# A two-layer hybrid trunk on one core: the order of the last work of layer 0 and the first of layer 1

## Chip, cores and metric

The kernel runs on one core of a Trainium2 chip. The metric is the device time of one execution in microseconds (us); of several runs the median is taken. The times before the change are 2558.21, 2558.35 and 2560.27 us.

## The reference, cut to what matters

Two layers, each applied to 512 latent tokens and 128 context tokens (640 rows, here five tiles of 128):

```python
h = rmsnorm(x, g_pre) * (1.0 + scale) + shift      # scale, shift per channel, one set per group
proj = h @ w_in                                     # columns of four mixers A, B, C, D
pa = proj[..., :N_A]                                # mixer A: q, k, v, gate z and the 16 columns a, b
...
y = jnp.sum(gates * br.astype(jnp.float32), axis=2).astype(x.dtype) @ p['w_out']
x = x + gate * rmsnorm(y, p['g_post'])
```

So between the layers the output projection of layer 0 gives y, y is normed and added to x, the new x is normed, scaled and shifted with layer 1's vectors, and multiplied with layer 1's w_in. Mixer A first needs its short convolution with a SiLU (on q, k, v), and from the columns a, b the decays of the delta rule.

## The kernel before, in words

The program is five instruction streams written by hand (TensorE, ScalarE, VectorE, GpSimd, and SyncE for DMA), each strictly in the order of its code, with semaphores between them. Every float32 product is made of three: each factor is split into a high part (a cast) and a low part (the difference), and hi*hi, hi*lo and lo*hi are summed in PSUM. A weight block is 128 columns of a matrix: `split_hi` on ScalarE casts it, `split_lo` on VectorE subtracts.

At the end of layer 0 the output is made in quarters of 256 columns: `out_quarter(q, t)` (line 1485) is 24 matmuls for quarter q of tile t. For each of the five tiles t a chain then goes through the engines:

- ScalarE `y_squares(t)` (line 2043): the sum of squares of the second half of y, once quarter 3 of the tile is there.
- VectorE `y_gated(t)`, GpSimd `y_power(t)` (a power of one column, line 488), VectorE `x_added(t)` (line 2806): the new x.
- ScalarE `x_squares(t)`, VectorE `x_mean(t)`, GpSimd `x_power(t)`, VectorE `x_normed(t)` (line 2817).
- TensorE `turn_tile(t)` (line 1492): eight transposes into PSUM; even tiles in the first 1024 columns of a PSUM region, odd tiles in the second.
- ScalarE `modulated_tile(t)` (line 2054): eight activations of 128 columns, scale and shift, PSUM to SBUF.
- VectorE `tile_split(t)` (line 2821): a cast to h_hi and a subtraction to h_lo; it counts `h_ready`.

Layer 1's first two projections don't wait for all tiles: `half_block(n, x)` (line 794) makes block n (0 or 1) for the columns of half x of the 640 tokens, 16 matmuls with the high weights and then 8 with the low ones, which wait for `lo_ready`. Half 0 needs tiles 0 to 2, half 1 all five. `ab_half(1, x)` (line 787) makes the columns a, b. TensorE's order at the boundary is: quarters (3,3), (2,4), turn 2, quarter (3,4), half_block(0,0), turn 3, half_block(1,0), turn 4, ab_half 0, half_block(0,1), ab_half 1, the fold of a and b (ten small matmuls, line 883, which wait for VectorE's copy `ab_row`), half_block(1,1), the sums of the decays (`gc_mm`, from line 891, which wait for `ab_v`), block 2 in whole (`unit(0, 0, 2)`, line 1093), and the transposes `A_front(0, 0)` (line 918), which wait until ScalarE has applied SiLU to the convolved q and k (`A_silu(0, 0, 2)`, line 1656, after `A_convolve(0, 1)` on VectorE).

VectorE's order in layer 1 begins with `A_convolve(0, 0)`, the copy `ab_row`, the low split of block 2 (`A_lo(2)`), the softplus and sigmoid steps on a, b (`ab_v`), a wait for `gc_mm`, and then `A_convolve(0, 1)` (lines 2383 to 2421). Lines 725, 728, 1562 and 2118 are helpers that record all matmuls, transposes, ScalarE copies and VectorE two-tensor operations, so a row is known by its tiles and its time.

Of the kernel before, what the change touches and what calls it, by code (L numbers as in the profile page):

```python
# [44 lines left out]
def program(nc, I, O):  # L45
# [3 lines left out]
    with ctx:  # L49
# [669 lines left out]
        def _(pe):  # L719
# [4 lines left out]
            def mm(out, l, r, start=True, stop=True):  # L724
                return T.matmul(out, l, r, start=start, stop=stop)  # L725
# [34 lines left out]
            for layer in range(DEPTH):  # L760
# [30 lines left out]
                        last = mm(M[0:32, at:at + HALF], ab_both[:, k, :], h_lo_v[:, k, of], False, k == KT - 1)  # L791
                    return last

                def half_block(n, x):

                    of = slice(HALF * x, HALF * x + HALF)
                    out = psum_a[n % 2][:, 512 * x:512 * x + HALF]
                    pe.wait_ge(hi_ready.sem, hi_ready.at(1, n + 1))
                    for k in range(KT):
                        mm(out, w_hi[:, n, k, :], h_hi_v[:, k, of], k == 0, False)  # L800
                        mm(out, w_hi[:, n, k, :], h_lo_v[:, k, of], False, False)
                    pe.wait_ge(lo_ready.sem, lo_ready.at(1, n + 1))
                    for k in range(KT):
                        last = mm(out, w_lo[:, n, k, :], h_hi_v[:, k, of], False, k == KT - 1)
                    return last

                if layer == 0:
                    pe.wait_ge(act_opening.sem, 1)

                    def rows(p):  # L810
                        pe.wait_ge(mod_in[p % MOD_SLOTS].sem, 2 * (p // MOD_SLOTS + 1) * 16)
                        if p >= 2:
                            pe.wait_ge(mod_ready.sem, mod_ready.at(0, p - 1))
                        out = mod_rows_at(p)
                        for k in range(KT):
                            g = 32 * (k % 4)
                            last = mm(out[g:g + 32, 0], cond[:, k, :], mod_slots[p % MOD_SLOTS][:, :, k, :], k < 4, k >= 4)
                        last.then_inc(mod_mm.sem, mod_mm.step)

                    def channels(p):  # L820
                        pe.wait_ge(mod_row.sem, mod_row.at(0, p + 1))
                        out = mod_rows_at(p)
                        mod_channels([out[:, 1, x, :] for x in range(2)])

                    def turned(k):
                        if k == 0:
                            pe.wait_ge(x_n.sem, x_n.at(0, 1))
                            pe.wait_ge(act_opening.sem, 2)
                        if k >= 2:
                            pe.wait_ge(ht_raw.sem, ht_raw.at(0, k - 1))  # L830
                        turn_input(k, psum_a[1] if k % 2 else M)

                    first_block = project(layer, 0, 0, 0, 0, KT, weights=False)

                    def piece(k):
                        if k == 0:
                            pe.wait_ge(hi_ready.sem, hi_ready.at(0, 1))
                            pe.wait_ge(lo_ready.sem, lo_ready.at(0, 1))
                        pe.wait_ge(h_ready.sem, h_ready.at(0, k + 1))
                        first_block(k)  # L840

                    rows(0)
                    rows(1)
                    channels(0)
                    rows(2)
                    channels(1)
                    turned(0)
                    turned(1)
                    rows(3)
                    channels(2)  # L850
                    turned(2)
                    rows(4)
                    channels(3)
                    turned(3)
                    piece(0)
                    rows(5)
                    channels(4)
                    turned(4)
                    piece(1)
                    rows(6)  # L860
                    channels(5)
                    turned(5)
                    piece(2)
                    rows(7)
                    channels(6)
                    turned(6)
                    piece(3)
                    channels(7)
                    turned(7)
                    for k in range(4, KT):  # L870
                        piece(k)
                    pe.wait_ge(ab_split.sem, ab_split.at(0, 1))
                    ab_half(0, 0)
                    ab_half(0, 1).then_inc(ab_mm.sem, ab_mm.step)
                    piece = project(0, 1, 1, 1, 1, 4)
                    piece(0)
                else:
                    pe.wait_ge(h_ready.sem, h_ready.at(1, TILES))
                    half_block(0, 1).then_inc(block_done.sem, block_done.step)
                    ab_half(1, 1).then_inc(ab_mm.sem, ab_mm.step)  # L880
                pe.wait_ge(ab_row.sem, ab_row.at(layer, 1))
                for t in range(TILES):
                    last = mm(M[:, AB_AT + 16 * t:AB_AT + 16 * t + 16], tmp640[0:32, 128 * t:128 * t + 128], fold_16[:, :])
                last.then_inc(ab_t.sem, ab_t.step)
                if layer:
                    half_block(1, 1).then_inc(block_done.sem, block_done.step)
                else:
                    piece(1)
                    piece(2)
                    piece(3)  # L890
                pe.wait_ge(ab_v.sem, ab_v.at(layer, 2))
                g = ab_s[:, 0:40]
                for d in range(2):
# [196 lines left out]
                        last = mm(at(1792, d), decTs[par][:, d, t, :], vn[:, d, :])  # L1090
                    last.then_inc(A_oa.sem, A_oa.step)

                unit(0, 0, 2)
                for u in range(3):
                    A_front(0, u)
                eighths(0, 3, 0, 2)
# [435 lines left out]
                if layer == 0:  # L1532
                    turn_tile(1)
                out_quarter(3, 3).then_inc(out_second.sem, out_second.step)
                out_quarter(2, 4).then_inc(block_done.sem, 2 * block_done.step)
                if layer == 0:
                    turn_tile(2)
                out_quarter(3, 4).then_inc(out_second.sem, out_second.step)
                if layer == 0:
                    pe.wait_ge(y_taken.sem, y_taken.at(0, 4))  # L1540
                    pe.wait_ge(h_ready.sem, h_ready.at(1, 3))
                    half_block(0, 0)
                    turn_tile(3)
                    half_block(1, 0)
                    turn_tile(4)
                    pe.wait_ge(ab_split.sem, ab_split.at(1, 1))
                    pe.wait_ge(ht_raw.sem, ht_raw.at(1, 4))
                    ab_half(1, 0)
# [3 lines left out]
        def _(act):  # L1552
# [21 lines left out]
            for layer in range(DEPTH):  # L1574
# [479 lines left out]
                def modulated_tile(t):  # L2054
                    g = int(t == 4)
                    act.wait_ge(mod_ready.sem, mod_ready.at(1, KT))
                    act.wait_ge(xt_mm.sem, xt_mm.at(1, t + 1))
                    A.drain()
                    for k in range(KT):
                        at = 1024 * (t % 2) + 128 * k  # L2060
                        last = A.activation(tile_f32[:, t, 128 * k:128 * k + 128], M[:, at:at + 128], ACT.Identity,
                                            scale=g_scale[:, k, g:g + 1], bias=mods[:, 1, k, g:g + 1])
                    last.then_inc(ht_raw.sem, ht_raw.step)
# [11 lines left out]
                if layer:  # L2075
                    for t in range(TILES):
                        y_squares(t)
                else:
                    y_squares(0)
                    y_squares(1)  # L2080
                    x_squares(0)
                    x_squares(1)
                    y_squares(2)
                    modulated_tile(0)
                    x_squares(2)
                    modulated_tile(1)
                    y_squares(3)
                    split_hi(1, 0, 0)
                    modulated_tile(2)
                    x_squares(3)  # L2090
                    y_squares(4)
                    split_hi(1, 1, 1)
                    x_squares(4)
                    modulated_tile(3)
                    modulated_tile(4)
# [3 lines left out]
        def _(dve):  # L2099
# [26 lines left out]
            def fence():  # L2126

                held(dve)
                dve.drain()  # L2129
# [38 lines left out]
            for layer in range(DEPTH):  # L2168
# [652 lines left out]
                def tile_split(t):  # L2821
# [4 lines left out]
                    fence()  # L2826
                    tt(lo, f, hi.bitcast(f32), ALU.subtract).then_inc(h_ready.sem, h_ready.step)

                out_lo(2)
                out_lo(3)  # L2830
                if layer == 0:
# [21 lines left out]
                else:  # L2853
# [14 lines left out]
                    tile_split(1)  # L2868
                    x_added(3)
                    tile_split(2)  # L2870
                    split_lo(1, 0, 0)
                    x_mean(3)
                    y_gated(4)
                    x_normed(3)
                    x_added(4)
                    split_lo(1, 1, 1)
                    x_mean(4)
                    tile_split(3)
                    x_normed(4)
                    tile_split(4)  # L2880


# [125 lines left out]
```

## Time and profile before

| what | us |
|---|---|
| median of 3 runs | 2558.35 |
| the profiled execution | 2561.4 |
| its span (first to last instruction) | 2559.8 |
| outside the span | 1.6 |
| TensorE matmul busy | 2458.2 (96%) |
| VectorE, ScalarE, GpSimd busy | 1335.8, 986.1, 321.4 |
| mean granted TensorE clock | 0.993 |

The span counts from the first instruction. PE is TensorE's matmul, DVE VectorE, ACT ScalarE, POOL GpSimd. In a timeline row stand the start, the time that the instruction or the run of instructions took, engine, line, operation, output and inputs, shapes, the count, and in brackets how long the engine had been idle before it and which engine ended that. Ends of pipelined instructions overlap the next start by a little. The granted clock is given as a share of 2.4 GHz, so 0.50 is 1.2 GHz.

### The profile page before, as it was taken

Reading aid. Unit: us, or ns where it says so; the run is one execution under the profiler, and the core shown is the slowest. Engines: PE = TensorE matmul, PEld = TensorE weight load, DVE = VectorE, ACT = ScalarE, POOL = GpSimd, SP = SyncE. Lnnn points to the kernel's source line nnn. Section 1 sums busy time; section 2 is a strip of 40 time slices with the busy share of each in tenths; the row PEclk is TensorE's granted clock in tenths of the full one; section 3 lists DMA queues with packets and bytes.
Section 4 is the critical chain, followed back from the end, with each engine's and each line's share of the span. In section 5 each row is a group of like instructions: output and inputs, shape, how many; then the busy total and the mean of one; then the engine's idle time right before and its main releaser. Section 6 shows DMA issues by size and latency. Waiting matters only on the chain. (4 is left out here: it accounts for less than half of the span.)

```text
span 2559.8 us, 56148 instructions
## 1 busy us (share of the span) xinstructions
PE 2458.2 (96%) x23072; PEld 2329.6 (91%) x23072; DVE 1335.8 (52%) x2343; ACT 986.1 (39%) x1869; POOL 321.4 (13%) x398
## 2 busy tenths in 40 slices
PE   6999899999999999999989998999999999999998
PEld 5889889999999999879988887899999999988898
DVE  5566653677334434653555666437773343356544
ACT  4555523333234324442355455323332443254322
POOL 1322210000011101200002222100000110011000
PEclk9999999999999999999989999999999999999999
DMA  7111023111343333214221110231113342222122
GB/s 266 45 32 39 31 62 121 43 50 43 107 112 90 87 108 90 70 48 146 91 75 37 39 39 23 91 107 34 50 51 89 83 97 77 85 68 69 50 101 83
DMA packets 55734, 193.86 MB, mean 76 GB/s; under 512 B 9080, under 2 KB 9246, under 8 KB 55376
## 3 DMA queue, kind: packets, MB, share of 16 engines
q1 hardware_dynamic: 40352, 147.34, 17.3%
q0 software_dynamic: 15152, 43.24, 6.3%
q8 instruction: 170, 2.79, 0.5%
q14 instruction: 60, 0.49, 0.1%
HBM read 177.97 MB, written 8.39 MB: 73 GB/s over the span
## 5 line engine op out<-in xcount | busy, mean ns | idle before, releaser
L725 PE MATMUL proj<-h_hi,w_hi 128*128 128x320 f32 x3072 | 748.4, 324 | 7.4 <-DVE h_lo L2118 4.0
L725 PE MATMUL proj<-h_lo,w_hi 128*128 128x320 f32 x3072 | 705.7, 310 | 0.0
L725 PE MATMUL proj<-h_hi,w_lo 128*128 128x320 f32 x3072 | 699.5, 310 | 1.6 <-issue 1.6
L2118 DVE TENSOR_TENSOR w_lo<-raw,w_hi 128x1024 fp32r<-128x1024 f32 x232 | 289.0, 1246 | 519.7 <-ACT w_hi L1562 519.3
L725 PEld LDWEIGHTS proj<-h_hi,w_hi 128*128 128x128 f32 x3072 | 504.0, 189 | 26.5 <-issue 7.6
L725 PEld LDWEIGHTS proj<-h_lo,w_hi 128*128 128x128 f32 x3072 | 517.0, 189 | 0.0
L725 PEld LDWEIGHTS proj<-h_hi,w_lo 128*128 128x128 f32 x3072 | 514.3, 188 | 1.7 <-issue 1.7
L725 PE MATMUL mix<-area 64*64 64x64 f32 (+7 forms) x8176 | 473.7, 238 | 27.4 <-DVE area L2335 12.0
L725 PEld LDWEIGHTS mix<-area 64*64 64x64 f32 (+4 forms) x8176 | 400.9, 141 | 87.8 <-issue 44.2
L1562 ACT ACTIVATE w_hi<-raw 128x1024 fp32r<-128x1024 f32 x232 | 245.6, 1059 | 585.3 <-PE proj L725 397.0
L1562 ACT ACTIVATE area<-mix 128x384 f32<-128x384 f32 (+8 forms) x422 | 186.8, 466 | 564.5 <-PE mix L725 414.8
L2118 DVE TENSOR_TENSOR area<-area 128x512 f32<-128x512 f32 (+6 forms) x236 | 161.7, 717 | 35.2 <-ACT merged L2040 15.3
L488 POOL TENSOR_TENSOR stat<-stat,neg_half 128x5 f32<-128x5 f32 (+2 forms) x40 | 50.6, 1265 | 756.9 <-DVE stat L2296 329.2
L728 PE MATMUL mix<-ident,area 128*128 128x128 f32 x748 | 113.2, 276 | 16.0 <-issue 7.1
L725 PE MATMUL mix<-y_hi,w_hi 128*128 128x320 f32 x512 | 120.9, 317 | 2.4 <-DVE merged L2118 1.7
L1562 ACT ACTIVATE area<-proj 128x128 f32<-128x128 f32 (+8 forms) x248 | 80.7, 392 | 106.9 <-PE proj L725 96.8
L725 PE MATMUL mix<-y_hi,w_lo 128*128 128x320 f32 x512 | 116.8, 309 | 0.0
L725 PE MATMUL mix<-y_lo,w_hi 128*128 128x320 f32 x512 | 116.7, 309 | 0.0
L728 PEld LDWEIGHTS mix<-ident,area 128*128 128x128 f32 x748 | 87.4, 141 | 28.1 <-issue 14.4
L1977 ACT ACTIVATE area<-mix,stat 128x640 f32<-128x640 f32 (+1 forms) x80 | 56.0, 705 | 103.1 <-DVE stat L2719 103.0
L725 PEld LDWEIGHTS mix<-y_hi,w_hi 128*128 128x128 f32 x512 | 84.1, 188 | 7.7 <-issue 5.2
L2118 DVE TENSOR_TENSOR area<-area,mix 128x384 f32<-128x384 f32 (+3 forms) x112 | 46.6, 455 | 77.1 <-ACT area L1562 77.1
(299 smaller groups left out, 2683.9 us busy)
## 6 DMA issues: line engine op xcount, KB each, us to landing
raw<-in_w_in SPq DMA_DIRECT2D x128, 512.0 KB, 3.5
raw<-in_w_mb SPq DMA_DIRECT2D x96, 512.0 KB, 3.5
raw<-in_w_mod POOLq DMA_DIRECT2D x32, 512.0 KB, 4.7
area<-in_bias POOLq DMA_DIRECT2D x64, 128.0 KB, 4.6
raw<-in_w_out SPq DMA_DIRECT2D x16, 512.0 KB, 3.4
out_x<-area SPq DMA_DIRECT2D x10, 512.0 KB, 2.6
merged<-in_w_mod SPq DMA_DIRECT2D x8, 512.0 KB, 11.4
area<-area POOLq DMA_DIRECT2D x64, 64.0 KB, 1.9
```

What stands on the lines that cost most here:

```text
L488: P.tensor_tensor(stat[:, at:at + cols], stat[:, at:at + cols], neg_half[:, 0:cols], ALU.pow).then_inc(done_sig.sem, done_sig.step)
L725: return T.matmul(out, l, r, start=start, stop=stop)
L728: return T.transpose(out, src, ident[:, :])
L1562: return A.activation(out, x, ACT.Copy, scale=scale)
L1977: last = A.activation(D_p[:, i % 2, j, cols], D_scores[j][:, cols], ACT.Exp, bias=stat[:, 2 * m + j:2 * m + j + 1], accum_out=stat[:, 16 + ...
L2118: return V.tensor_tensor(out, a_, b_, op)
```

## The change

On TensorE turn 2 moves ahead of quarter (2,4). Turn 4 moves into half_block(1,0), between its high and its low weights. half_block(1,1) moves ahead of the fold, and block 2, which came in one piece after the decay sums, is cut into eight pieces of six matmuls: one ahead of the fold, five behind it, two behind the decay sums. On ScalarE tile 2 is scaled ahead of the high split of block 0, and tile 4 is scaled for its first four activations only. On VectorE the low splits of blocks 0 and 1 move behind steps of tiles 3 and 4, and a new `modulated_half(4)` makes the other four scalings, straight from PSUM, ahead of `tile_split(4)`.

```diff
@@ TensorE @@
-                def half_block(n, x):
+                def half_block(n, x, before_lo=None):
 
                     of = slice(HALF * x, HALF * x + HALF)
                     out = psum_a[n % 2][:, 512 * x:512 * x + HALF]
...
                         mm(out, w_hi[:, n, k, :], h_lo_v[:, k, of], False, False)
+                    if before_lo:
+                        before_lo()
                     pe.wait_ge(lo_ready.sem, lo_ready.at(1, n + 1))
...
                     ab_half(1, 1).then_inc(ab_mm.sem, ab_mm.step)
+                    half_block(1, 1).then_inc(block_done.sem, block_done.step)
+                    piece = project(1, 2, 2, 2, 2, KT)
+                    piece(0)
                 pe.wait_ge(ab_row.sem, ab_row.at(layer, 1))
...
                 last.then_inc(ab_t.sem, ab_t.step)
-                if layer:
-                    half_block(1, 1).then_inc(block_done.sem, block_done.step)
-                else:
-                    piece(1)
-                    piece(2)
-                    piece(3)
+                for i in range(1, 6 if layer else 4):
+                    piece(i)
                 pe.wait_ge(ab_v.sem, ab_v.at(layer, 2))
...
-                unit(0, 0, 2)
+                if layer:
+                    piece(6)
+                    piece(7)
+                else:
+                    unit(0, 0, 2)
...
                 out_quarter(3, 3).then_inc(out_second.sem, out_second.step)
-                out_quarter(2, 4).then_inc(block_done.sem, 2 * block_done.step)
                 if layer == 0:
                     turn_tile(2)
+                out_quarter(2, 4).then_inc(block_done.sem, 2 * block_done.step)
                 out_quarter(3, 4).then_inc(out_second.sem, out_second.step)
...
                     turn_tile(3)
-                    half_block(1, 0)
-                    turn_tile(4)
+                    half_block(1, 0, lambda: turn_tile(4))
@@ ScalarE @@
-                    for k in range(KT):
+                    for k in range(KT // 2 if t == 4 else KT):
...
                     y_squares(3)
+                    modulated_tile(2)
                     split_hi(1, 0, 0)
-                    modulated_tile(2)
                     x_squares(3)
@@ VectorE @@
+                def modulated_half(t):
+                    dve.wait_ge(xt_mm.sem, xt_mm.at(1, t + 1))
+                    for k in range(KT // 2, KT):
+                        at = 1024 * (t % 2) + 128 * k
+                        V.tensor_scalar(tile_f32[:, t, 128 * k:128 * k + 128], M[:, at:at + 128], g_scale[:, k, 1:2], mods[:, 1, k, 1:2], ALU.mult, ALU.add)
+                    fence()
...
                     tile_split(2)
-                    split_lo(1, 0, 0)
                     x_mean(3)
                     y_gated(4)
+                    split_lo(1, 0, 0)
+                    x_added(4)
                     x_normed(3)
-                    x_added(4)
+                    x_mean(4)
+                    x_normed(4)
                     split_lo(1, 1, 1)
-                    x_mean(4)
                     tile_split(3)
-                    x_normed(4)
+                    modulated_half(4)
                     tile_split(4)
```

## Rows read from the trace of the kernel before

**Rows 1.** The page, part 1, and the table by stage at the boundary (its first line names the columns)

```profile
PE 2458.2 (96%) x23072; PEld 2329.6 (91%) x23072; DVE 1335.8 (52%) x2343; ACT 986.1 (39%) x1869; POOL 321.4 (13%) x398
...
core 0: us, PE busy (x) PEld busy (x) DVE busy (x) ACT busy (x) POOL busy (x), PEclk, DMA share, GB/s
...
1328.00:1330.00 2.00, 2.00 (x9) 2.00 (x9) 0.75 (x4) 1.13 (x2) 0.00 (x0) 0.50 0.11 43
...
1332.00:1334.00 2.00, 2.00 (x18) 2.00 (x17) 0.45 (x4) 1.47 (x4) 0.00 (x0) 1.00 0.00 0
```

**Rows 2.** The timeline of TensorE at the boundary

```profile
1287.26 0.28 PE L725 MATMUL proj<-w_hi,h_hi 128*128 128x256 f32 x1
...
1290.14 1.04 PE L728 MATMUL mix<-ident,area 128*128 128x128 f32 x8
...
1296.57 0.38 PE L725 MATMUL proj<-h_hi,w_hi 128*128 128x320 f32 x1 [2.53 <-issue]
...
1301.70 1.04 PE L728 MATMUL mix<-ident,area 128*128 128x128 f32 x8
...
1308.53 1.09 PE L728 MATMUL mix<-ident,area 128*128 128x128 f32 x8 [2.28 <-DVE area L2819]
...
1314.74 0.63 PE L725 MATMUL proj<-h_hi,w_hi 128*128 128x320 f32 x1 [2.80 <-DVE h_lo L2118]
...
1319.84 0.30 PE L725 MATMUL mix<-h_hi,ab_both 128*32 128x320 f32 x1
...
1324.40 1.91 PE L725 MATMUL mix<-fold,tmp 32*128 32x16 f32 x10 [2.06 <-DVE tmp L2394]
1326.24 0.64 PE L725 MATMUL proj<-h_hi,w_hi 128*128 128x320 f32 x1
...
1332.31 0.29 PE L725 MATMUL mix<-ab_s,tri 128*128 128x20 f32 x2
...
1333.35 0.54 PE L725 MATMUL proj<-h_hi,w_hi 128*128 128x320 f32 x2
...
1340.47 1.04 PE L728 MATMUL mix<-ident,area 128*128 128x128 f32 x8
```

**Rows 3.** The timeline of VectorE, same stretch

```profile
1286.72 0.75 DVE L2819 TENSOR_SCALAR area<-area,stat 128x1024 f32<-128x1024 f32 x1 [0.76 <-POOL stat L488]
...
1291.45 1.28 DVE L2809 SCALAR_TENSOR_TENSOR area<-area,stat 128x1024 f32<-128x1024 f32 x1
1294.48 0.69 DVE L2825 CAST h_hi<-merged 128x1024 fp32r<-128x1024 f32 x1 [1.74 <-ACT merged L2061]
1295.25 1.23 DVE L2118 TENSOR_TENSOR h_lo<-merged,h_hi 128x1024 fp32r<-128x1024 f32 x1
...
1297.65 0.68 DVE L2118 TENSOR_TENSOR area<-proj,area 128x512 f32<-128x512 f32 x1
...
1299.43 1.28 DVE L2809 SCALAR_TENSOR_TENSOR area<-area,stat 128x1024 f32<-128x1024 f32 x1 [0.24 <-POOL stat L488]
...
1324.28 1.20 DVE L2118 TENSOR_TENSOR w_lo<-raw,w_hi 128x1024 fp32r<-128x1024 f32 x1
...
1329.86 0.14 DVE L2408 SCALAR_TENSOR_TENSOR ab_s<-ab_s,exp_alog 128x40 f32<-128x40 f32 x1
```

**Rows 4.** The timeline of ScalarE, same stretch

```profile
1291.55 2.90 ACT L2061 ACTIVATE merged<-mix,mod,g_scale 128x128 f32<-128x128 f32 x8
1294.53 1.06 ACT L2051 ACTIVATE merged<-area 128x1024 f32<-128x1024 f32 x1
...
1295.59 0.58 ACT L2045 ACTIVATE merged<-proj 128x512 f32<-128x512 f32 x1
...
1338.14 1.27 ACT L1658 ACTIVATE area<-area 128x1282 f32<-128x1282 f32 x1
```

**Rows 5.** The timeline of GpSimd, the power of one column

```profile
1302.32 0.55 POOL L488 TENSOR_TENSOR stat<-stat,neg_half 128x1 f32<-128x1 f32 x1 [3.10 <-DVE stat L2815]
```

**Rows 6.** The timeline of TensorE in layer 0: the same fold after dense matmuls

```profile
52.27 1.28 PE L725 MATMUL mix<-fold,tmp 32*128 32x16 f32 x10
```

## The prediction

> **What bounds the kernel now.** I read the page first: TensorE is busy for 96% of the span, so a change pays only where it idles, or where its clock is down [rows 1]. I then read the timeline of TensorE for idle times of over 2 us. Four of them stand in the 44 us that the diff touches: 2.53, 2.28, 2.80 and 2.06 us, 9.67 together [rows 2]. The first has no named releaser, but VectorE's low split of tile 2 ends at 1295.25 + 1.23 = 1296.48, 0.09 before it ends [rows 3]. The others name x_normed(4), tile_split(4) and the copy ahead of the fold.
>
> The clock is the second loss. At 1328 the granted clock is 0.50, the 1.2 GHz level, though TensorE is busy throughout; at 1332 it is 1.00, 2.4 GHz [rows 1]. In matmuls: the 48 of block 2 take 1340.47 - 1333.35 = 7.12 us, 0.148 each, so 24 are worth 3.5. half_block(0,0) took 1301.70 - 1296.57 = 5.13, half_block(0,1) 1319.84 - 1314.74 = 5.10, half_block(1,1) 1332.31 - 1326.24 = 6.07 [rows 2]. Each came behind an idle time, and lost 1.6, 1.6 and 2.5. The 2.28 us ahead of turn 4 cost nothing of this kind: its eight transposes took 1.09, those of turn 2 behind dense matmuls 1.04 [rows 2]. A wait of over 2 us can cost its length and up to 2.6 us more, then, but needn't.
>
> Last I read VectorE, ScalarE and GpSimd in the same stretch, to rebuild their queues in the new order. Neither the transfers nor GpSimd end any of the four waits.
>
> **Tile 2.** Turn 2 now waits for x_normed(2), which ends at 1286.72 + 0.75 = 1287.47; before, quarter (2,4) started at 1287.26 [rows 2, 3]. With 0.06 to the first transpose, as at 1308.53, the quarters slip by 0.27: they end at 1294.3, not 1294.04 (1296.57 less the idle 2.53). Transposes take 1.04 and reach ScalarE 0.14 later, so modulated_tile(2) runs from 1288.7 to 1291.6 instead of from 1291.55 to 1294.45 [rows 2, 4]. The high split of block 0, now behind it, must wait for quarter (2,4) until 1291.3 anyway: nothing lost. VectorE is free after x_added(3), at 1291.45 + 1.28 = 1292.73, so tile_split(2), 2.0 us, ends at 1294.7 instead of 1296.48. half_block(0,0) starts at 1294.8: 1.8 earlier, with 0.45 of idle time in place of 2.53. I take full clock, so it ends at 1298.3.
>
> **Tile 3.** ScalarE squares x of tile 3 from 1292.8 (1.06) and y of tile 4 from 1294.4 (0.58) [rows 4]. On VectorE y_gated(4) now stands ahead of the low split of block 0: it runs to 1295.8 (0.68 for the 512 columns), the split 1.2 more to 1297.0 [rows 3]; TensorE wants it at 1297.2, 16 matmuls after its start, so this new order costs nothing, with 0.2 to spare. x_added(4) follows, to 1298.4, then x_normed(3) to 1299.1. Turn 3 thus starts at 1299.1 (TensorE waits 0.6), against 1301.70: 2.6 gained.
>
> **Tile 4.** Between the start of x_added(4) and the end of x_power(4) lie 1302.32 + 0.55 - 1299.43 = 3.44 us [rows 3, 5]; from 1297.1 that gives 1300.5, and x_normed(4) ends at 1301.3. The high half of half_block(1,0) ends at 1302.3, so turn 4 behind it doesn't wait, and the 2.28 us are gone. Behind it stand the low half of half_block(1,0) and ab_half 0; the low split of block 1, now behind x_normed(4), is there at 1302.5, and TensorE wants it at 1303.1. ScalarE scales tile 3 from 1300.3 to 1303.2 and half of tile 4 (half of 2.90) to 1305.0. VectorE: tile_split(3) to 1305.2, the new half modulation, tile_split(4) in 2.0. No row shows a scaling of 128 columns from PSUM on VectorE. At the rate of x_normed, SBUF to SBUF (0.75 for 1024), the four cost 0.4 [rows 3]; at ScalarE's price, half of 2.90, 1.45 [rows 4]. The nearest row is a PSUM operand on VectorE, 0.68 for 512 [rows 3]: I take that plus the starts of three more instructions, 0.9, and keep both ends. The Trainium skill, "VectorE: DVE Perf Modes", section "Why PSUM operands drop a tier", says that a PSUM operand keeps float32 at the plain rate; by that x_normed's price is out, and 0.7 to 0.9 in. Its wait is for turn 4, which is over at 1303.4, and behind it on VectorE stands only tile_split(4). That so ends at 1308.1, and half_block(0,1) starts at 1308.2, not 1314.74: 6.55 earlier, after 1.3 us of idle time in place of 2.80.
>
> The DMA queue of SyncE stores the new tiles ahead of loading blocks 2 and 3: x_added(4), which frees the last store, comes 2.3 earlier, and block 3, whose buffer the low split of block 1 frees, is not used before A_front. No cost.
>
> The idle time ahead of half_block(0,1) is shorter than 2.28, behind which the clock held, so I take 3.5 us for half_block(0,1) instead of 5.10 (bounds 3.5 and 5.1). ab_half 1 then ends 8.15 earlier than before, at 1314.0.
>
> **Fold and block 2.** The fold's wait of 2.06 is covered by half_block(1,1) and the first piece, 30 matmuls, 4.4 us: the copy was there at 1324.3, less 8.15 is 1316.2. The piece needs the low split of block 2, 1324.28 + 1.20 - 8.15 = 1317.3 [rows 3]; TensorE comes to it at 1317.5. After dense matmuls the fold takes 1.28 [rows 6], not 1.91, and is over at 1319.7 (before: 1326.24). Pieces 1 to 5, 30 matmuls, take 4.4. Under them ab_v comes as before 3.8 us after the fold (1329.86 + 0.14 - 1326.24), so the decay sums start at 1324.1, not 1332.31: 8.2 earlier.
>
> **What is late next.** Behind the sums VectorE convolves k and ScalarE applies its SiLU, which ended at 1338.14 + 1.27 = 1339.41 [rows 4], 7.1 after the sums started. TensorE had 1.04 of sums and 7.12 of block 2 to do, and came at 1340.47, a microsecond later: the chain was hidden. Now six of the eight pieces lie ahead of the sums, and only 1.04 and two pieces, 1.8, behind them. TensorE is done at 1326.9, the SiLU at 1339.41 - 8.2 = 1331.2. So a new wait of some 4.3 us opens ahead of A_front(0, 0), with all that is queued on TensorE behind it, and the pieces moved forward buy nothing but the cover of the fold. The transposes start at 1331.2 instead of 1340.47: **9.3 us earlier**. From there TensorE, ScalarE and VectorE have the work and order of before.
>
> The new wait is longer than any of the four, so a stretch at half clock behind it is likely. Bounds: 0 (as behind 2.28) and 2.6 (as behind the fold); I take 1.6, as behind 2.53 and 2.80. The Trainium skill, "TensorE: Matmul & The Clock Gate", section "HAM oscillation — how this bites in real kernels", tells of a kernel whose waits send each next burst back to half rate; by that the sum stands with the 1.6, at 7.7, and not at the 9.3 of a clock that holds. The trace agrees behind three of its four waits.
>
> **Sum.** 9.3 - 1.6 = 7.7 us. The profiled execution, 2561.4 (a span of 2559.8 and 1.6 outside it), would be 2553.7. It lies 3.05 above the median of the runs shown; off that median, 2558.35, the forecast is 2550.7.
>
> **The rivals.**
> (a) The clock holds through the new wait: 2549.0. For it: the wait of 2.28 that cost nothing. Against it: three of the four waits were followed by half clock.
> (b) Half clock strikes twice or long: 1.6 behind the wait ahead of half_block(0,1) and 2.6 ahead of A_front, and the half modulation at 1.45, 0.55 above what I took. 9.3 - 1.6 - 2.6 - 0.55 = 4.5 gained, 2553.8. For it: half_block(1,1) lost 2.5. Against it: 1.3 us is shorter than any wait that cost the clock.
> (c) Slower: the 4.3 us wait leaves TensorE at half clock through the whole opening of the first head, where transposes and lone pieces wait for ScalarE in turn. By the code the A_front group holds 35 transposes (1.04 for eight, 4.6 us) and the 96 matmuls of two blocks (0.148 each, 14.2 us). At half clock these 18.8 us take 18.8 more: 18.8 - 9.3 = 9.5 lost, 2567.9. It decides if the half clock outlasts 9.3 us of matmuls. Against it: the longest such stretch lasted 1332.31 - 1326.24 = 6.1 us.
> (d) No change: the SiLU stays where it was because something that doesn't move holds the sums or the convolution (block 2's weights from memory, the padding by GpSimd): 2558. Against it: each of these hangs on the low split of block 0 or on tile_split(4), which come earlier.
>
> **How the numbers follow.** Forecast 0.53, (a) 0.22, (b) 0.17, (c) 0.04, (d) 0.04. About 0.2%, 5.1 us, is what a measurement of this kernel can tell from no change; it lies at 2553.2. The forecast and (a) are faster, (b) is about one third faster and two thirds the same: faster 0.79, same 0.17, slower 0.04. The range goes from (a) with the half modulation at 0.4 and a run-to-run 1 us, 2547.5, to (b) with 1 us, 2554.8.
>
> **What would show it.** Right: idle times of some 0.5, 0.6 and 1.3 us ahead of half_block(0,0), turn 3 and half_block(0,1), none ahead of turn 4 and of the fold, about 4 us ahead of the transposes of A_front(0, 0), released by ScalarE's SiLU, and half clock only behind that. From half_block(0,0) to those transposes there should be 36.4 us, where before there were 43.9. Wrong: no wait ahead of A_front, a wait inside half_block(0,0) or half_block(1,0) for low weights or for x_normed(4), or half clock ahead of the fold.

## The result, and the profile after

| | before | changed |
|---|---|---|
| median of 22 runs each, us | 2563.14 (2558.21 to 2568.22) | 2557.72 (2554.08 to 2561.65) |
| profiled execution: time, span, mean clock | 2561.4, 2559.8, 0.993 | 2556.5, 2554.9, 0.995 |

The ratio is 0.9978, 95% interval [0.9972, 0.9984]: faster by 5.6 us, between 4.1 and 7.2. The sign is as forecast, and so are the waits at the boundary, one of them 0.5 us longer. The forecast time, 2550.7, is 7.0 too low, and the measured one lies above the range: the median it was set against, of three runs, is 4.8 below that of 22, and the gain is 2 us smaller than the forecast 7.7.

The timeline of TensorE in the changed kernel, at the boundary (layer 0 came 0.36 us later to turn 1 in this execution):

```profile
1287.89 1.09 PE L728 MATMUL mix<-ident,area 128*128 128x128 f32 x8
...
1295.11 0.38 PE L725 MATMUL proj<-h_hi,w_hi 128*128 128x320 f32 x1 [0.39 <-issue]
1299.48 1.09 PE L728 MATMUL mix<-ident,area 128*128 128x128 f32 x8 [0.61 <-DVE area L2823]
1302.76 1.03 PE L728 MATMUL mix<-ident,area 128*128 128x128 f32 x8
1309.06 0.41 PE L725 MATMUL proj<-h_hi,w_hi 128*128 128x320 f32 x1 [1.76 <-DVE h_lo L2122]
...
1312.69 0.31 PE L725 MATMUL mix<-h_hi,ab_both 128*32 128x320 f32 x1
...
1319.74 1.28 PE L725 MATMUL mix<-fold,tmp 32*128 32x16 f32 x10
...
1325.45 0.29 PE L725 MATMUL mix<-ab_s,tri 128*128 128x20 f32 x2
...
1332.69 2.46 PE L728 MATMUL mix<-ident,area 128*128 128x128 f32 x10 [4.20 <-ACT area L1662]
```

Against [rows 2]: the waits of 2.53, 2.28, 2.80 and 2.06 us are now 0.39, none (0.61 ahead of turn 3), 1.76 and none, and a new one of 4.20 stands ahead of A_front(0, 0), ended by ScalarE's SiLU. half_block(0,1) takes 1312.69 - 1309.06 = 3.6, not 5.1: full clock. TensorE's busy time is that of [rows 1], 2458.2.

VectorE in the changed kernel, tiles 3 and 4, and under it ScalarE:

```profile
1304.43 1.23 DVE L2122 TENSOR_TENSOR h_lo<-merged,h_hi 128x1024 fp32r<-128x1024 f32 x1
1305.57 1.36 DVE L2837 TENSOR_SCALAR merged<-mix,g_scale,mod 128x128 f32<-128x128 f32 x4
1307.01 0.69 DVE L2829 CAST h_hi<-merged 128x1024 fp32r<-128x1024 f32 x1
1307.78 1.22 DVE L2122 TENSOR_TENSOR h_lo<-merged,h_hi 128x1024 fp32r<-128x1024 f32 x1
```

```profile
1303.94 1.51 ACT L2065 ACTIVATE merged<-mix,mod,g_scale 128x128 f32<-128x128 f32 x4 [0.31 <-PE mix L728]
...
1331.28 1.27 ACT L1662 ACTIVATE area<-area 128x1282 f32<-128x1282 f32 x1
```

The half modulation takes 1.36 us on VectorE, nearly the 1.51 of ScalarE's half; [rows 4] have 2.90 for all eight. The reader can already see there that it saves nothing: ScalarE, left to go on from 1303.94, would have ended at 1306.84 (1303.94 + 2.90), and VectorE's half ends at 1306.93.

Where the clock is down, in the table by stage (the number behind POOL is the granted clock), of the changed kernel, then of the kernel before:

```profile
1332.60:1336.00 3.40, 3.31 (x16) 3.10 (x17) 2.55 (x4) 2.59 (x7) 0.00 (x0) 0.56 0.39 149
...
1361.00:1365.00 4.00, 2.28 (x29) 2.03 (x25) 4.00 (x3) 1.22 (x4) 4.00 (x3) 0.74 0.01 4
...
1585.00:1590.00 5.00, 4.62 (x108) 4.48 (x104) 1.72 (x4) 2.22 (x7) 0.00 (x0) 0.68 0.02 3
```

```profile
1368.00:1372.00 4.00, 2.28 (x42) 1.88 (x40) 4.00 (x3) 1.66 (x6) 4.00 (x3) 1.00 0.02 4
...
1590.00:1595.00 5.00, 4.64 (x150) 4.40 (x150) 1.83 (x4) 2.71 (x9) 0.00 (x0) 1.00 0.02 3
```

The first row of the changed kernel is the price of the new wait. The other two answer, event by event, to the two rows of before: code that the change doesn't touch, behind waits of 1.72 and 2.58 us that both kernels have, at half clock in one profile and at full clock in the other. Those cost 1.5 and 1.9 us. Are they the change's doing, or chance? That was the first question for the experiments.

### The profile page after: what moved, and what is told of

Read it like the earlier page. It is cut to its first block and busy times, and to the rows that moved or that the text cites. A ratio compares the mean times of both kernels' runs of the same rounds, so it can differ in the third digit from the quotient of the medians.

```text
span 2554.9 us, 56150 instructions
## 1 busy us (share of the span) xinstructions
PE 2458.2 (96%) x23072; PEld 2327.8 (91%) x23072; DVE 1336.3 (52%) x2347; ACT 985.5 (39%) x1865; POOL 321.2 (13%) x398
```

## The experiments

To compare profiles in which layer 0 takes different times, three marks are read from each: the start of turn 1, of A_front(0, 0), and of the first predicated copy of the first head on VectorE, behind the whole A_front group. All waits that the diff can alter lie between the first and the last. In us, starts as the timelines have them, and their differences:

| profile | turn 1 | A_front | copy | turn 1 to A_front | A_front to copy | turn 1 to copy |
|---|---|---|---|---|---|---|
| before | 1283.52 | 1340.47 | 1365.08 | 56.95 | 24.61 | 81.56 |
| e5_before_b | 1285.75 | 1342.78 | 1367.39 | 57.03 | 24.61 | 81.64 |
| e6_before_c | 1284.23 | 1338.86 | 1363.47 | 54.63 | 24.61 | 79.24 |
| changed | 1283.88 | 1332.69 | 1358.01 | 48.81 | 25.32 | 74.13 |
| e1_after_again | 1287.84 | 1336.65 | 1361.97 | 48.81 | 25.32 | 74.13 |
| e7_after_c | 1284.52 | 1333.33 | 1359.91 | 48.81 | 26.58 | 75.39 |
| e2_tiles_only | 1280.51 | 1330.21 | 1354.82 | 49.70 | 24.61 | 74.31 |
| e3_fold_only | 1285.07 | 1340.57 | 1366.08 | 55.50 | 25.51 | 81.01 |
| e4_conv_early | 1282.39 | 1326.84 | 1352.71 | 44.45 | 25.87 | 70.32 |
| e8_no_half | 1282.32 | 1330.75 | 1356.03 | 48.43 | 25.28 | 73.71 |
| e9_conv_hi | 1286.23 | 1330.68 | 1355.62 | 44.45 | 24.94 | 69.39 |
| e10_conv_hi_no_half | 1282.67 | 1326.75 | 1351.71 | 44.08 | 24.96 | 69.04 |
| e11_warm | 1283.42 | 1332.24 | 1356.59 | 48.82 | 24.35 | 73.17 |
| e12_turn2_back | 1286.02 | 1337.35 | 1362.84 | 51.33 | 25.49 | 76.82 |

**Both kernels again, unaltered (e1, e5, e6, e7).** No edit.

> The changed kernel, unaltered, for a second profile. Theory A (the gain is made at the boundary and part of it is lost later by chance of the clock): A_front(0, 0) again waits some 4.2 us and starts some 36 to 38 us after the first matmul of half_block(0,0) (37.6 in the first profile, 43.9 before); but which of the later waits of 1.7 and 2.6 us in mixer A (first head, and the last head's levels) are followed by half clock differs from the first profile, where both were. Ratio to the kernel before 0.9970 to 0.9985. Theory B (the later losses belong to the changed kernel): the same two waits are followed by half clock again.

> The kernel before, unaltered, for a second profile. Its chain from turn 1 to the first predicated copy of the first head took 81.6 us in the first profile, with 5.7 us lost to half clock behind three waits. Theory A (where half clock strikes is chance, from execution to execution): the waits are the same within 0.1 us, but one or more of the half-clock stretches lies elsewhere, and the chain takes 78 to 82 us; the time from the start to turn 1, which no kernel changes, differs by 1 to 4 us from 1283.5. Theory B (the pattern belongs to the kernel): 81.6 within 0.3 and the same three stretches.

> A third profile of the kernel before; as for the second. Theory A: again another pattern, and the mean of the chain over the three profiles is 79 to 81 us, so that a gain of 7.4 us, read from one profile of each kernel, is some 1 to 2 us too large. Theory B: 81.6.

> A third profile of the changed kernel. From turn 1 to the first predicated copy it took 74.1 us twice. Theory A: 74.1 to 74.5, as only one wait is long enough here to cost the clock; the stretches behind the later waits of 1.7 and 2.6 us at half clock in one or none of the places. Theory B: both places as in the first profile.

e1: ratio 0.9982 [0.9973, 0.9991], A_front 48.81 from turn 1 as in the first profile, and the waits of 1.72 and 2.1 us in mixer A both followed by full clock. e7 has half clock behind the first of them, not the second; with 75.39 from turn 1 to the copy it also lies above the 74.1 to 74.5 that I expected. So theory B, the same two waits at half clock each time, falls: in one and the same program chance decides. That the change has no part in it isn't shown. Behind the copy the three profiles of before hold full clock at both places and take 1194.7, 1194.8 and 1194.7 us to the end of the span; those of the changed kernel take 1196.9, 1193.4 and 1197.2, on average 1.1 more. Of the eleven profiles of altered kernels in the table seven have half clock behind the wait of 1.72 us, and ten take longer than 1194.8 behind the copy.

The kernel before varies at the boundary itself, but not in every profile. The second (e5) repeats the first: 81.64, the same waits within 0.1, and half_block(0,0) and half_block(0,1) again take 5.1 and 5.2. I had expected a half-clock stretch elsewhere; there theory B's pattern came. The third (e6) has 79.24. The timeline of TensorE in the third:

```profile
1297.28 0.38 PE L725 MATMUL proj<-h_hi,w_hi 128*128 128x320 f32 x1 [2.53 <-issue]
1300.87 1.03 PE L728 MATMUL mix<-ident,area 128*128 128x128 f32 x8
1308.40 1.09 PE L728 MATMUL mix<-ident,area 128*128 128x128 f32 x8 [2.97 <-DVE area L2819]
1314.63 0.42 PE L725 MATMUL proj<-h_hi,w_hi 128*128 128x320 f32 x1 [1.26 <-DVE h_lo L2118]
...
1318.25 0.31 PE L725 MATMUL mix<-h_hi,ab_both 128*32 128x320 f32 x1
...
1322.80 1.80 PE L725 MATMUL mix<-fold,tmp 32*128 32x16 f32 x10 [2.06 <-DVE tmp L2394]
```

half_block(0,0) takes 1300.87 - 1297.28 = 3.6 behind the same 2.53 us, where it took 5.13 in [rows 2], and half_block(0,1) 3.6. My expectation that the waits stay within 0.1 us failed: two of them shift, 2.28 to 2.97 and 2.80 to 1.26, as TensorE comes earlier or later to chains of the other engines. Behind the longer one, 2.97, the clock fell this time (0.66 from 1308.4 to 1313.4), where it held behind the 2.28 of the first two profiles. The means of three, 80.81 and 74.55, differ by 6.3 us: inside the interval of the timed ratio, 4.1 to 7.2. One pair of profiles had said 7.4.

Layer 0, which the diff reorders only at its very end, brings turn 1 between 1280.5 and 1287.8. The table by stage shows part of that: the granted clock in mixer A of layer 0, of before, of e1 and of e2:

```profile
60.00:120.00 60.00, 54.94 (x828) 51.56 (x827) 33.89 (x45) 32.46 (x70) 19.20 (x11) 0.97 0.13 39
...
300.00:360.00 60.00, 52.76 (x881) 47.98 (x880) 32.67 (x70) 20.52 (x47) 11.12 (x8) 0.97 0.02 7
```

```profile
60.00:120.00 60.00, 54.90 (x787) 51.54 (x787) 33.26 (x45) 32.13 (x69) 19.20 (x11) 0.94 0.12 39
...
300.00:360.00 60.00, 52.84 (x869) 48.19 (x868) 29.85 (x63) 19.99 (x46) 12.34 (x8) 0.94 0.02 7
```

```profile
60.00:120.00 60.00, 55.24 (x861) 51.75 (x861) 33.82 (x45) 34.16 (x76) 19.21 (x11) 1.00 0.14 47
...
300.00:360.00 60.00, 51.88 (x883) 46.85 (x882) 33.99 (x72) 22.52 (x48) 11.18 (x8) 1.00 0.05 15
```

The order of their clocks in these two stretches, 1.00, 0.97, 0.94, is the order of their turn 1, 1280.5, 1283.5, 1287.8. The other profiles follow it loosely: the three with the highest sum of the two clocks, 1.97 or more (e2, e8, e4), have the earliest turn 1, 1280.5 to 1282.4; those with 1.94 lie between 1282.7 and 1286.0, those with less between 1283.9 and 1287.8. The whole time goes with the clock as well: of the 44 executions of the kernel before that were timed beside e1 and e9, the five with a mean granted clock of 0.995 took 2556.2 to 2560.4 us, the six with 0.990 or 0.991 took 2564.6 to 2569.0.

**The two halves of the change apart (e2, e3).** e2 takes the new order of fold and block 2 back out of the changed kernel, e3 puts it alone into the kernel before:

```diff
-                    half_block(1, 1).then_inc(block_done.sem, block_done.step)
-                    piece = project(1, 2, 2, 2, 2, KT)
-                    piece(0)
...
-                for i in range(1, 6 if layer else 4):
-                    piece(i)
+                if layer:
+                    half_block(1, 1).then_inc(block_done.sem, block_done.step)
+                else:
...
-                if layer:
-                    piece(6)
-                    piece(7)
-                else:
-                    unit(0, 0, 2)
+                unit(0, 0, 2)
```

> The changed kernel with the fold and block 2 in the order of before (half_block(1,1) behind the fold, block 2 whole behind the decay sums). Theory A (the moved pieces bought only a wait for the SiLU): the fold waits about 2.3 us, half_block(1,1) takes 3.5 to 6.1, no wait of over 1 us ahead of A_front, which starts -1.5 to +0.7 us against the changed kernel's; time within 1.5 us of the changed kernel, ratio to before 0.997 to 0.9985. Rival (the pieces are worth their cover of the fold): A_front 2 to 4 us later than in the changed kernel, ratio 0.9988 to 0.9995.

> The kernel before with the new order of fold and block 2 alone. Theory A: the fold no longer waits, A_front waits 3 to 4.5 us for the SiLU and starts 0.5 to 2 us earlier than before, counted from ab_half 1; time -2 to 0 us, ratio 0.9992 to 1.0000. Rival (the pieces pay in full: 2.06 of wait and 2.5 of clock): -4 to -5 us, ratio 0.998.

e2: ratio 0.9977 [0.9967, 0.9988], that of the whole change. e3: 0.9999 [0.9990, 1.0009], that of none. TensorE in e2, then in e3:

```profile
1305.68 0.41 PE L725 MATMUL proj<-h_hi,w_hi 128*128 128x320 f32 x1 [1.75 <-DVE h_lo L2119]
1314.14 1.75 PE L725 MATMUL mix<-fold,tmp 32*128 32x16 f32 x10 [2.34 <-DVE tmp L2395]
1322.05 0.29 PE L725 MATMUL mix<-ab_s,tri 128*128 128x20 f32 x2
...
1330.21 1.04 PE L728 MATMUL mix<-ident,area 128*128 128x128 f32 x8
```

```profile
1310.07 1.97 PE L728 MATMUL mix<-ident,area 128*128 128x128 f32 x8 [2.27 <-DVE area L2822]
...
1340.57 2.46 PE L728 MATMUL mix<-ident,area 128*128 128x128 f32 x10 [4.21 <-ACT area L1661]
```

In e2 the fold waits 2.34, its matmuls and half_block(1,1) run at half clock, and yet the transposes of A_front start, without a wait, 0.9 us later than in the changed kernel: 0.2 outside the upper end of what I expected there. By the first predicated copy that lead is gone: there e2, at 74.31, stands between the changed kernel's 74.13 and 75.39, as that one has paid for its 4.2 us wait with 0.7 to 2.0 of clock. In e3 the fold doesn't wait, A_front waits 4.21 for the SiLU, and turn 1 to the copy takes 81.01, against the 80.81 of before. So the tiles carry the whole gain; moving fold and block 2 trades one wait for another, as the prediction had it. The rival, that the pieces pay, falls twice.

**The chain behind the new wait (e4, e9).** In layer 1 the convolution and the SiLU go ahead of the decay sums; e9 also moves ScalarE's cast of block 3:

```diff
@@ ScalarE @@
                 if layer == 0:
                     lam_exp(0)
+                else:
+                    A_take(0, 1)
+                    A_hi(3)
...
-                A_take(0, 1)
+                if layer == 0:
+                    A_take(0, 1)
+                else:
+                    A_silu(0, 0, 2)
...
-                A_hi(3)
-                A_silu(0, 0, 2)
+                if layer == 0:
+                    A_hi(3)
+                    A_silu(0, 0, 2)
                 A_take(0, 2)
@@ VectorE @@
                 V.scalar_tensor_tensor(ab(8), ab(6), -1.0, ab(6), ALU.mult, ALU.max).then_inc(ab_v.sem, ab_v.step)
+                if layer:
+                    A_convolve(0, 1)
...
-                A_convolve(0, 1)
+                if layer == 0:
+                    A_convolve(0, 1)
```

(e4 leaves `A_hi(3)` where it was.)

> The changed kernel; in layer 1 the convolution of k and the SiLU of q and k go ahead of the decay sums (ScalarE takes block 1 before the exponentials of a and b, VectorE convolves k while ScalarE takes the logarithm). Theory A (the wait of 4.2 us ahead of A_front is the chain through the decay sums): that wait falls to under 1 us, A_front starts 3 to 4.2 us earlier than in the changed kernel, and the time falls by 2 to 4 us below the changed kernel's, ratio to before 0.9963 to 0.9972. Rival (ScalarE is the bound there: two more table loads of 1.3 us each, and copies out of PSUM behind them): the transposes start earlier but the next ones wait for ScalarE, and the time falls by under 1 us.

> The kernel of e4_conv_early with one more step moved: ScalarE casts block 3 right behind taking block 1, in an idle time of 2.2 us, and no longer between the exponentials and the copies of A_front. Theory A (what is left of the wait, 1.45 us ahead of the second group of transposes, is ScalarE's queue): that wait falls to 0.3 to 0.9, turn 1 to the first predicated copy takes 69.0 to 69.9 us (70.3 in e4, 74.1 to 75.4 in the changed kernel), ratio to before 0.996 to 0.998. Rival (the wait is for the copies out of PSUM themselves): 1.3 to 1.5 as in e4.

e4: ratio 0.9971 [0.9960, 0.9981]; e9: 0.9968 [0.9956, 0.9979]. TensorE at A_front, in e4 and in e9:

```profile
1326.84 1.04 PE L728 MATMUL mix<-ident,area 128*128 128x128 f32 x8
1329.33 0.44 PE L728 MATMUL mix<-ident,area 128*128 128x128 f32 x2 [1.45 <-ACT area L1566]
```

```profile
1330.68 1.04 PE L728 MATMUL mix<-ident,area 128*128 128x128 f32 x8
1332.25 0.44 PE L728 MATMUL mix<-ident,area 128*128 128x128 f32 x2 [0.54 <-ACT area L1566]
```

The 4.20 us are gone, and A_front starts 4.4 us earlier, 0.2 more than the upper end of what I expected; the median of e4, 2555.40, is 3.0 below the 2558.37 of e1, measured beside it. So the wait was the chain through the decay sums. The rival had a part in it: in e4 the second group of transposes waits 1.45 for ScalarE, which costs 0.9 of the gain by the copy (70.32 against 69.39 in e9, where that wait is 0.54, as in the kernel before).

**The half modulation (e8), and all together (e10).** ScalarE scales all of tile 4:

```diff
-                    for k in range(KT // 2 if t == 4 else KT):
+                    for k in range(KT):
...
-                    modulated_half(4)
```

> The changed kernel without the half modulation on VectorE: ScalarE scales all of tile 4. By the profile of the changed kernel VectorE ends its half at 1306.93 (1.36 us behind tile_split(3)); ScalarE, which began tile 4 at 1303.94, would end all eight (2.91) at 1306.85. Theory A (the half buys nothing): tile_split(4) starts within 0.15 us of where it did, the wait ahead of half_block(0,1) stays at 1.7 to 1.8, and A_front starts 37.4 to 37.7 us after the first matmul of half_block(0,0). Rival (half of 2.9 is saved, as the change intends): everything behind 1.0 to 1.5 us later.

> As e9_conv_hi, and ScalarE scales all of tile 4, without the half modulation on VectorE. Theory A: 0.1 to 0.2 us faster than e9 in the chain, the wait ahead of half_block(0,1) 1.6; turn 1 to the first predicated copy 68.8 to 69.8; ratio to before 0.996 to 0.998, so it beats both kernels.

TensorE in e8:

```profile
1307.35 0.42 PE L725 MATMUL proj<-h_hi,w_hi 128*128 128x320 f32 x1 [1.63 <-DVE h_lo L2122]
```

e8 was executed once: the wait ahead of half_block(0,1) is 1.63 and A_front comes 0.4 us earlier than in the changed kernel, slightly more than expected. The half modulation costs a little and saves nothing. e10, e9 with this edit, has a ratio of 0.9954 [0.9939, 0.9969], a median of 2550.43 against 2562.72 for the kernel before beside it, and 69.04 from turn 1 to the copy, 0.35 less than e9, where 0.1 to 0.2 was expected. Its ratio lies below the expected 0.996 to 0.998. It beats both kernels, and the changed one by 5.1 us between these marks (e9 by 4.7).

**The clock behind the new wait (e11).** 24 matmuls, whose result is not used, fill the wait:

```diff
                     piece(7)
+                    pe.wait_ge(proj_taken.sem, proj_taken.at(1, 2))
+                    for i in range(24):
+                        mm(psum_a[1][:, 0:HALF], w_hi[:, 0, i % KT, :], h_hi_v[:, i % KT, 0:HALF])
```

> The changed kernel with 24 matmuls more (3.5 us) in the wait of 4.2 us ahead of A_front, into a PSUM region that is free there; their result is not used. Theory A (half clock behind the wait costs 0.7 to 2.0 us between A_front and the first predicated copy, 25.3 to 26.6 against 24.6 in the kernel before): A_front starts as before the addition within 0.1 (48.8 from turn 1), the clock stays at 1.00, and A_front to the first predicated copy takes 24.5 to 24.8. Rival (the stage is longer for ScalarE's queue, not for the clock): 25.3 again.

TensorE in e11, and the clock of that stretch:

```profile
1332.24 1.06 PE L728 MATMUL mix<-ident,area 128*128 128x128 f32 x8 [0.69 <-ACT area L1665]
```

```profile
1332.00:1336.00 4.00, 3.51 (x27) 3.29 (x27) 3.02 (x4) 3.86 (x9) 0.00 (x0) 1.00 0.31 116
```

A_front starts at the same 48.82, the clock holds, and the copy comes 1.0 us earlier (24.35 against 25.32, a little below the 24.5 that I expected at least). So the longer stage is the clock's doing, not that of ScalarE's queue. Held against e11, half clock behind this wait cost 1.0 us in the first two profiles of the changed kernel, not the 0.7 that their difference from the kernel before gives.

**Tile 2's step (e12).** Turn 2 and its scaling go back:

```diff
-                if layer == 0:
-                    turn_tile(2)
                 out_quarter(2, 4).then_inc(block_done.sem, 2 * block_done.step)
+                if layer == 0:
+                    turn_tile(2)
...
-                    modulated_tile(2)
                     split_hi(1, 0, 0)
+                    modulated_tile(2)
```

> The changed kernel with turn 2 behind quarter (2,4) and the scaling of tile 2 behind the cast of block 0, as before. Theory A (tile 2's step moves the start of half_block(0,0) alone, the chain of tiles 3 and 4 behind it hangs on x_added(4) and turn 3): half_block(0,0) waits about 2.3 us instead of 0.4 and starts 1.8 later from turn 1, and all behind it moves 1.5 to 2.0 later plus half clock of 0 to 1.6; turn 1 to A_front 50.3 to 52.5 instead of 48.8. Rival (tile 2's step is worth nothing, since the chain of tile 4 is what counts): turn 1 to A_front 48.8 to 49.3.

TensorE in e12:

```profile
1299.07 0.38 PE L725 MATMUL proj<-h_hi,w_hi 128*128 128x320 f32 x1 [2.54 <-issue]
...
1304.20 1.03 PE L728 MATMUL mix<-ident,area 128*128 128x128 f32 x8
```

half_block(0,0) waits 2.54 again and starts 13.05 from turn 1, not 11.23; it takes 5.13 us, at half clock for a part, and the wait ahead of turn 3 is gone. A_front comes at 51.33, 2.5 later. So in this one execution tile 2's step is worth 2.5 of the 8.1 between the first profiles (56.95 - 48.81): 1.8 of wait, the rest half clock.

## Why the prediction was right or wrong

**What bounds the kernel, tiles 2 to 4.** The mechanism held: 0.39, 0.61 and 1.76 us of idle time where 0.45, 0.6 and 1.3 were said, turn 4 without a wait, full clock in half_block(0,0) and (0,1). For the clock in half_block(0,1) the ground given was luck: that it holds behind 2.28 us was so in two profiles of before, but behind 2.27 us in e3 the transposes of turn 4 took 1.97, not 1.09. Behind the 1.6 to 1.8 us ahead of half_block(0,1) it held in all ten profiles that have this wait. From half_block(0,0) to A_front it is 37.6 us, not 36.4. One term was mis-sized: the half modulation at 1.36, not 0.9. I had taken the rate of a long PSUM row; four short instructions came close to the upper bound, ScalarE's price. Another section of the page that the prediction names would have put it nearer: the Trainium skill, "VectorE: DVE Perf Modes", section "The TRN2 errata — SBUF-src ops pay a fixed extra latency per instruction", has a table by which a VectorE instruction from PSUM to SBUF takes 120 cycles and the row's own at 0.96 GHz; with 128 cycles for 128 columns that is an estimate of 1.03 us for four. The trace shows 1.36. Another 0.3 went where half_block(1,1) and the first piece took 4.7, not 4.4.

**Fold, block 2, and what is late next.** This part held: no wait at the fold, 4.20 us where 4.3 was said, released by the SiLU, and nothing bought by the pieces (e2, e3). Against the kernel before, half clock behind it cost 0.7, 0.7 and 2.0 in three profiles, 1.1 on average, where I took 1.6 between 0 and 2.6. The clock never held there, so rival (a) falls; (b) falls as half clock did not strike ahead of A_front, (c) as its stretch stayed under 6 us, where it needed 9.3, (d) as the chain moved. The Trainium skill, "TensorE: Matmul & The Clock Gate", section "HAM oscillation — how this bites in real kernels", tells of a kernel in which each burst behind a long wait starts at half rate; this wait bore it out in all profiles of the changed kernel, and those of 1.7 and 2.6 us only in some.

**Sum: the step that failed.** Two of its terms. First, the base. The sum was made against one execution and then set off the median of three runs, 2558.35. Over 22 runs the same kernel has 2563.14 (2563.05 and 2562.72 in the two series beside the experiments); these three were among its fastest, which was chance. That is 4.8 of the 7.0 us. From 2563.14 the forecast would have been 2555.4, in a range of 2552.3 to 2559.6. I gave 1 us for the spread between runs; it is 10.

Second, the gain: 5.6 by the ratio, not 7.7. I took the half clock of one profile of before, 5.7 us behind three waits, as what every execution loses. The second profile does, the third takes 2.3 less from turn 1 to the copy, and the mean over three is 80.81, not 81.56. By the means, A_front comes 56.20 - 48.81 = 7.4 earlier, not 9.3 (0.75 for the profile, 0.5 for the half modulation, 0.6 for smaller delays on the way), and the new wait's clock takes 1.1 of it: 6.3. I let all work behind A_front take the time of before; behind the copy the three profiles of the changed kernel take 1.1 more on average, which leaves 5.2.

What stays open: the 6.3 or 5.2 of three profiles each and the 5.6 of the runs agree within the interval, and no more can be told; whether the changed boundary makes half clock in the first head likelier, or three profiles of before were lucky there, was not tried; and that turn 1 comes later at a lower clock in layer 0 is shown, but not that the clock makes up all of the 7 us.

## What to carry to other kernels

A covered wait is worth its length only if the chain behind it is shorter than the work left to hide it: of two waits in series, follow the second one's chain from its source before moving work ahead of the first. Here the pieces moved gained nothing as long as the convolution stood behind the sums (e3); with the convolution moved, the wait fell away (e4, e9, e10). No run moves the convolution without the pieces; in e2, which has the order of before there, A_front had no wait for it to shorten. And one profile shows one draw of the clock: before a stretch at half clock is counted as a gain, look for the same wait elsewhere in the trace, and set a forecast of a fifth of a per cent off many runs, not off three.

## What was not expected of the hardware

The same wait, in the same code, is followed by half clock in one execution and not in the next: in the changed kernel 1.72 us in the first head, at 1.00 (e1) or at 0.66 to 0.74 as the mean of 4 or 5 us, and in the kernel before the 2.53 us ahead of half_block(0,0), which takes 5.1 us in two profiles and 3.6 in the third. Runs of one kernel on one core spread by 10 us, 2558.2 to 2568.2, and on the whole the slower ones have the lower mean clock (0.990 to 0.991 against 0.995). The wait of 4.2 us cost the clock in all six profiles that have it (0.50 in the 2 us behind it), and 24 matmuls in it kept the clock at 1.00.
